# Two of the four weight-block sums of a seven-product unit on Pool instead of VectorE

## The diff under test

Pool makes the first two sums of each unit, `w11 - w01` into `sums[1]` and `w01 - w00` in place; VectorE makes the third from the first and a raw block (`sums[1] + w00`, the same value as before), and the fourth as before. VectorE no longer waits for the weights to land and for the earlier unit's products, but for Pool (`pool_mixed`); TensorE waits for Pool before the product that reads the sum made in place.

```diff
@@ pool
             for dst, src in par_list[2:PAR_FIRST]:
                 pool.dma_start(dst, src).then_inc(rows_in, 16)
+            def mix_weights(name):
+
+                unit, w, sums = fast[name], unit_weights(name), mixes(name)
+                n = unit_no(0, int(name[2:]))
+                pool.wait_ge(ring_full[n % RING], landed(n))
+                pool.wait_ge(ring_rest[n % RING], landed(n))
+                if unit:
+                    pool.wait_ge(product_done, 5 * unit - 2)
+                nc.gpsimd.tensor_tensor(sums[1], w[:, 4:8, SEQ:], w[:, 0:4, SEQ:], ALU.subtract).then_inc(pool_mixed, 1)
+                nc.gpsimd.tensor_tensor(w[:, 0:4, SEQ:], w[:, 0:4, SEQ:], w[:, 0:4, 0:SEQ], ALU.subtract) \
+                    .then_inc(pool_mixed, 1)
+
+            for n in range(2, 12):
+                mix_weights(f"ab{n}")
@@ tensor, other_products
-                pe.wait_ge(weights_mixed, 4 * unit + 3)
+                pe.wait_ge(weights_mixed, 2 * unit + 1)
                 pe.wait_ge(tokens_mixed, 3)
                 pe.wait_ge(first_copied, unit + 1)
                 product(name, 0, token_mix[1], sums[0], False).then_inc(product_done, 1)
...
                 product(name, 2, token_mix[2], sums[1], True)
                 pe.wait_ge(copied, 3 * unit + 1)
+                pe.wait_ge(pool_mixed, 2 * (unit + 1))
                 product(name, 0, token_mix[0], weight_block(n, 0, 1), False).then_inc(product_done, 1)
...
-                pe.wait_ge(weights_mixed, 4 * unit + 4)
+                pe.wait_ge(weights_mixed, 2 * unit + 2)
@@ vector
             def mix_weights(name):
 
                 unit, w, sums = fast[name], unit_weights(name), mixes(name)
-                n = unit_no(0, int(name[2:]))
-                dve.wait_ge(ring_full[n % RING], landed(n))
-                dve.wait_ge(ring_rest[n % RING], landed(n))
                 if unit:
-                    dve.wait_ge(product_done, 5 * unit - 2)
-                V.tensor_tensor(sums[1], w[:, 4:8, SEQ:], w[:, 0:4, SEQ:], ALU.subtract).then_inc(weights_mixed, 1)
-                V.tensor_tensor(w[:, 0:4, SEQ:], w[:, 0:4, SEQ:], w[:, 0:4, 0:SEQ], ALU.subtract) \
-                    .then_inc(weights_mixed, 1)
-                dve.wait_ge(weights_mixed, 4 * unit + 2)
-                V.tensor_tensor(sums[0], w[:, 4:8, SEQ:], w[:, 0:4, SEQ:], ALU.subtract).then_inc(weights_mixed, 1)
+                    dve.wait_ge(weights_mixed, 2 * unit)
+                dve.wait_ge(pool_mixed, 2 * unit + 1)
+                V.tensor_tensor(sums[0], sums[1], w[:, 0:4, 0:SEQ], ALU.add).then_inc(weights_mixed, 1)
...
 
             def mix_last(name):
 
                 unit, w, sums = fast[name], unit_weights(name), mixes(name)
                 dve.wait_ge(product_done, 5 * unit + 1)
-                dve.wait_ge(weights_mixed, 4 * unit + 3)
+                dve.wait_ge(weights_mixed, 2 * unit + 1)
```

More of the change, by code:

```diff
@@ L287, in build @@
         weights_mixed = sem("weights_mixed")
+        pool_mixed = sem("pool_mixed")
         first_done = sem("first_done")
@@ L557, in wait_unit, with unit_weights @@
                 eng.wait_ge(copied, 3 * fast[name] + 3)
+        def unit_weights(name):
+            return ring[:, unit_no(0, int(name[2:])) % RING, :].rearrange("p (k n) -> p k n", k=KC)
         block = ctx.enter_context(nc.Block())
@@ L1644, in first_copy @@
                 if name == "ab8":
-                    act.wait_ge(weights_mixed, 4 * fast["ab7"] + 4)
+                    act.wait_ge(weights_mixed, 2 * fast["ab7"] + 2)
                 fn(place(name, 0, 0), held_part(name, 0), ACT.Copy).then_inc(first_copied, 1)
@@ L2059, in mix_tokens @@
                     V.tensor_tensor(token_mix[i], x, y, op).then_inc(tokens_mixed, 1)
-            def unit_weights(name):
-                return ring[:, unit_no(0, int(name[2:])) % RING, :].rearrange("p (k n) -> p k n", k=KC)
             def mix_weights(name):
                 unit, w, sums = fast[name], unit_weights(name), mixes(name)
-                n = unit_no(0, int(name[2:]))
-                dve.wait_ge(ring_full[n % RING], landed(n))
-                dve.wait_ge(ring_rest[n % RING], landed(n))
                 if unit:
-                    dve.wait_ge(product_done, 5 * unit - 2)
-                V.tensor_tensor(sums[1], w[:, 4:8, SEQ:], w[:, 0:4, SEQ:], ALU.subtract).then_inc(weights_mixed, 1)
-                V.tensor_tensor(w[:, 0:4, SEQ:], w[:, 0:4, SEQ:], w[:, 0:4, 0:SEQ], ALU.subtract) \
-                    .then_inc(weights_mixed, 1)
-                dve.wait_ge(weights_mixed, 4 * unit + 2)
-                V.tensor_tensor(sums[0], w[:, 4:8, SEQ:], w[:, 0:4, SEQ:], ALU.subtract).then_inc(weights_mixed, 1)
+                    dve.wait_ge(weights_mixed, 2 * unit)
+                dve.wait_ge(pool_mixed, 2 * unit + 1)
+                V.tensor_tensor(sums[0], sums[1], w[:, 0:4, 0:SEQ], ALU.add).then_inc(weights_mixed, 1)
             def mix_last(name):
```

## The computation

```python
def _mixer_ab(x, pos, w_in, ...):
    proj = x @ w_in
    rq, rk, rv, rg, mq, mk, mv, mo, mi, mf = _split(proj, RET_SPLITS + ML_SPLITS)
    ...                       # rotary, retention, conv, mLSTM, norms, gates
    return jnp.concatenate([y_ret, y_ml], axis=-1) @ w_out

def reference(x, ...):
    h = x
    for layer in range(2):
        mix = _mixer_ab(h, ...) if layer == 0 else _mixer_cd(h, ...)
        h = _layernorm(ALPHA * h + mix, ...)
        h = _layernorm(ALPHA * h + _moe(h, ...), ...)
    return h
```

## Where the time went without the edit

| | before |
|---|---|
| median of 3 runs | 977.47 us (976.28 to 979.36) |
| profiled execution, its own time | 975.02 us |
| span in the profile | 973.1 us |
| granted TensorE clock, mean | 0.998 |
| PE busy (matmul) | 940.3 us, 97% |
| VectorE (DVE) busy | 358.4 us, 37% |
| ScalarE (ACT) busy | 233.2 us, 24% |
| Pool busy | 15.2 us, 2%, 29 instructions |
| chain that ended last | PE 79%, DMA 15%, DVE 3%, issue 1%, ACT 1% |

### Profiler output for the unedited kernel

One profiled execution on the slowest core, in us unless ns is written; L12 is line 12 of the kernel. 1 busy time (PEld: TensorE's weight loads), 2 busy tenths in 40 slices (PEclk: granted clock), 3 DMA queues, 4 the chain that ended last, 5 costly groups with the idle time before them and its releaser, 6 DMA issues.

```text
span 973.1 us, 10781 instructions
## 1 busy us (share of the span) xinstructions
PE 940.3 (97%) x4272; PEld 549.6 (56%) x4272; DVE 358.4 (37%) x847; ACT 233.2 (24%) x497; POOL 15.2 (2%) x29
## 2 busy tenths in 40 slices
PE   9999999999999999999999999999999999999996
PEld 8888988744533453333585568887545333443322
DVE  4666686523422121120335344644225220131204
ACT  1123353310311120110303353433513111111101
POOL 2000000000000000000000000000000000000001
PEclk9999999999999999999999999999999999999999
DMA  8984433453799999999995233444546899999994
GB/s 276 338 295 140 171 124 137 184 205 140 298 395 423 421 422 421 402 419 416 391 327 192 87 131 129 173 140 191 189 172 260 351 418 421 420 422 419 419 419 168
DMA packets 65782, 278.87 MB, mean 287 GB/s; under 512 B 8852, under 2 KB 9216, under 8 KB 41920
## 3 DMA queue, kind: packets, MB, share of 16 engines
q1 hardware_dynamic: 63856, 271.60, 71.1%
q0 software_dynamic: 1872, 6.53, 1.9%
HBM read 277.04 MB, written 1.06 MB: 286 GB/s over the span
## 4 chain that ended last, share of the span: by engine, by line
PE 79%; DMA 15%; DVE 3%; issue 1%; ACT 1%; SPq 0%; DVEq 0%
PE bank L746 63%; DMA ring<-in_moe_w_up 12%; PE bank L813 10%; DMA ring<-in_moe_w_down 2%; PE bank L1192 2%; PE bank L816 2%; DMA ring<-in_w_in_ab 1%; PE bank L1554 1%; PE bank L1197 1%; PE bank L905 1%; DVE feat L2280 1%; PE bank L1099 0%; ACT feat L1622 0%; PE bank L1140 0%; DVE stat L2589 0%
## 5 line engine op out<-in xcount | busy, mean ns | idle before, releaser
L746 PE MATMUL bank<-ring,feat 128*64 128x512 f32 (+1 forms) x1152 | 228.6, 595 | 3.0 <-ACT feat L1622 2.7
L746 PE MATMUL bank<-ring,hT 128*64 128x512 f32 (+1 forms) x544 | 161.0, 596 | 8.9 <-DMA ring<-in_moe_w_up 5.5
L746 PEld LDWEIGHTS bank<-ring,feat 128*64 128x64 f32 (+1 forms) x1152 | 74.2, 131 | 142.6 <-issue 131.0
L1622 ACT ACTIVATE feat<-bank 32x512 f32<-32x512 f32 (+3 forms) x128 | 60.8, 494 | 385.4 <-PE bank L746 241.3
L746 PE MATMUL bank<-hT,ring 128*128 128x256 f32 x640 | 140.1, 379 | 0.2 <-DMA ring<-in_w_in_ab 0.2
L746 PEld LDWEIGHTS bank<-hT,ring 128*128 128x128 f32 x640 | 121.8, 191 | 16.4 <-DMA ring<-in_w_in_ab 0.6
L746 PE MATMUL bank<-ring,yT 128*128 128x512 f32 x256 | 112.8, 595 | 0.0
L746 PEld LDWEIGHTS bank<-ring,hT 128*64 128x64 f32 (+1 forms) x544 | 59.3, 149 | 93.9 <-issue 87.1
L2579 DVE COPY feat<-bank 32x512 f32<-32x512 f32 (+1 forms) x56 | 38.5, 687 | 145.9 <-PE bank L746 145.4
L746 PEld LDWEIGHTS bank<-ring,yT 128*128 128x128 f32 x256 | 47.9, 190 | 55.3 <-issue 55.1
L2569 DVE TENSOR_TENSOR feat<-feat,bank 128x512 f32<-128x512 f32 x16 | 11.0, 688 | 172.7 <-PE bank L746 172.7
(11 more groups left out here) (276 smaller groups left out, 802.5 us busy)
## 6 DMA issues: line engine op xcount, KB each, us to landing
ring<-in_moe_w_up SPq DMA_DIRECT2D x60, 1024.0 KB, 16.8
ring<-in_moe_w_gate SPq DMA_DIRECT2D x56, 1024.0 KB, 13.3
ring<-in_moe_w_down SPq DMA_DIRECT2D x56, 1024.0 KB, 12.1
ring<-in_w_in_ab SPq DMA_DIRECT2D x24, 1024.0 KB, 9.0
ring<-in_w_in_cd SPq DMA_DIRECT2D x24, 1024.0 KB, 13.6
ring<-in_w_out_ab SPq DMA_DIRECT2D x8, 1024.0 KB, 6.1
ring<-in_moe_w_down SPq DMA_DIRECT2D x16, 512.0 KB, 17.5
ring<-in_w_out_cd SPq DMA_DIRECT2D x8, 1024.0 KB, 6.0
```

The costliest lines, as they stand in the source:

```text
L746: return nc.tensor.matmul(o, l, r, start=start, stop=stop)
L1622: return nc.scalar.activation(o, i, f, **kw)
```

## Forecast, written ahead of the run

TensorE was taken as the limit in the unit stage. Waits longer by 0.2 to 1.1 us at ab7 and 0 to 0.5 one unit later made +0.2 to +1.6, likeliest +0.8: 978.3 us, range 976.3 to 981.0.

## Measured

The edit cost 0.71% of the run time.

| | before | after |
|---|---|---|
| median | 977.28 us (974.60 to 979.96, 7 runs) | 984.82 us (981.76 to 985.70, 7 runs) |
| ratio | | 1.0071, 95% interval 1.0058 to 1.0084 |
| profiled execution, span | 975.02 us, 973.1 us | 985.04 us, 983.2 us |

A forecast was written before the change was run, and what follows sets the result against it.

The forecast's parts named there:

- Where VectorE's time mattered: Unit stage: TensorE is the limit; VectorE holds it up only at 127.93 us, ab7's last product, by 0.72 us.
- Pool's speed: Pool's sums in the units: 2.5 us for 128x1024, estimated from 1.26 us for 128x512.
- The collision: Before ab7's last product: VectorE's sum beside Pool takes 1.2 to 2.1 us; PE waits 0.2 to 1.1 us longer.
- the addition of ab8 that ab9 needs: One unit after ab7: the addition, needed at about 145.4 us, ends up to 0.9 us later, costing 0 to 0.5.
- The claim that elsewhere the sums land 1 us or more ahead of the matmuls: Units other than those two places: Pool's sums expected 1 us or more before the matmuls that read them.
- The other side: Units without work in between: Pool sums of 4 us or more cost some 4 us, 981.5 us; slower 0.17.

The follow-up runs named there:

- a second trace: The changed kernel run once more with no edit, for a second trace: 987.16 us in a single run.

## Looking back

### Why the prediction was wrong

**The main cause.** The kernel took 984.82 us, slower by 0.71% or some 7 us, where +0.2 to +1.6 us were forecast, because VectorE's third sum (`sums[1] + w00`) stands still while Pool makes its second, in place. The addition that TensorE waits for comes behind that sum in VectorE's order. The two collide in nine of the ten units; VectorE's 1.22 us become up to 3.29. Letting Pool's second sum wait until VectorE's third was done, with nothing else changed, brought the ratio to before from 1.0071 back to 1.0002 (0.9988 to 1.0016). Of some 7 us, 4.84 are seen directly: at three waits of TensorE of 1.20, 2.87 and 1.09 us, where there was one of 0.72, its lag behind the trace of before grows by 1.36, 2.23 and 1.25 us. The rest isn't traced to a cause: 1.7 us are a stretch of TensorE at 1.2 instead of 2.4 GHz at 60 us, which also came where nothing collided with the third sum (Pool making the first sum alone, 980.68 us), and the lag of the later stages came at other places in a second trace.

**Where VectorE's time mattered: right.** The prediction took TensorE for the limit and the last product of unit ab7 for the place that hurts, with a release that can't come earlier. That place gave the largest loss, 2.23 us.

**Pool's speed: right.** Estimated at 2.5 us for a 128x1024 sum from the 1.26 us of a 128x512 one, measured 2.35.

**The collision: seen, and mis-sized; this is the step that failed.** The prediction read a VectorE operation of 1.22 us beside Pool, against 0.70 alone, as a slowdown by a factor of 1.75 and gave the third sum 1.2 to 2.1 us. So it expected the chain of Pool's first and VectorE's third sum to grow by 0.2 to 1.1 us. The third sum took 3.28 us there. Slowness beside another engine was a wait for its end: at the end of the kernel before, Pool's operation ran from 966.21 to 967.47 and VectorE's started at 966.79 and ended at 968.01, 0.54 us after Pool's end. Read as a wait, the same row gives for the third sum all of Pool's second, 2.35 us as measured, and about 1 us more, some 3.3 us; the chain at ab7 is then 2.35 + 0.1 + 3.3 = 5.75 us against 3.6, about 2.2 us longer. The lag measured there grew by 2.23 us.

**Unit ab9 and unit ab6.** For the addition of ab8 that ab9 needs, 0 to 0.5 us were forecast, and 1.09 came, for the same reason. The claim that elsewhere the sums land 1 us or more ahead of the matmuls failed at ab6: there VectorE's fourth sum stood behind Pool's first (2.92 us instead of 1.22), Pool's second behind that, and VectorE's third behind that one; 1.20 us of wait that the prediction hadn't counted. With Pool's second sum held back the fourth still took 2.92 us and the wait was gone, so the fourth's delay alone doesn't make it.

**The other side.** The prediction's way to a slower kernel, 981.5 us, was a Pool sum of 4 us or more beside VectorE. Pool never was that slow: its longest sums, 3.33 and 3.52 us, were two in which Pool stood behind VectorE. The reverse case, VectorE held by Pool, made the time.

**What the Trainium skill says.** The Trainium skill, page "SBUF — State Buffer", sections "Who interferes with whom" and "SBUF: two separate sides", says that a VectorE instruction with two SBUF inputs contends with a Pool instruction that reads SBUF, and that whichever starts first holds the shared ports for the whole instruction while the other fully blocks. This case's traces agree, in both orders: 3.29 instead of 1.22 us for VectorE, 3.39 instead of 2.35 us for Pool. Which of the two goes first can't always be read from the recorded starts (the last pair of rows below).

### What to carry to other kernels

Before work goes from VectorE to Pool, ask what VectorE does with two SBUF operands while Pool runs: each such operation costs it about what is left of Pool's. Two Pool operations back to back, with a VectorE operation that depends on the first, were what did the harm here; a wait that put Pool's second behind the VectorE operation cost nothing measurable, since the second had slack. And when an operation is longer beside another engine, compare the two ends before taking a ratio of the durations.

### What the runs showed of the hardware

The operand's place decides, as far as this trace shows. In the changed kernel VectorE additions with one operand in PSUM ran beside Pool unhindered, 0.68 us at 32.57 us and 0.42 us at 66.48 us; the operation at 33.35 us, all of whose operands are in SBUF, took 2.07 us and not the 0.69 it took before the change, and the third sum 1.21 us once Pool was done:

```profile
32.52 2.35 POOL L716 TENSOR_TENSOR ring<-ring 128x1024 f32<-128x1024 f32 x1
32.57 0.68 DVE L2118 TENSOR_TENSOR yT<-bank,yT 128x512 f32<-128x512 f32 x1
33.35 2.07 DVE L2121 TENSOR_TENSOR feat<-yT 128x512 f32<-128x512 f32 x1
35.35 1.21 DVE L2086 TENSOR_TENSOR tok<-tok,ring 128x1024 f32<-128x1024 f32 x1
```

A 128x1024 sum of two SBUF operands in float32 takes Pool 2.35 us and VectorE 1.22 us, each alone. The recorded start doesn't always tell who goes first: in this pair VectorE's starts 0.10 us after Pool's, and yet it was Pool that took 1.17 us more.

```profile
49.99 3.52 POOL L715 TENSOR_TENSOR tok<-ring 128x1024 f32<-128x1024 f32 x1 [15.12 <-PE bank L831]
50.09 1.21 DVE L2093 TENSOR_TENSOR ring<-ring,tok 128x1024 f32<-128x1024 f32 x1
```
